# The last down tile in four token groups, and the closing norm's row vectors in PSUM

### Which function is being tuned?

```python
D_MODEL = 1024; SEQ = 512; DEC_BATCH = 8; DEC_SEQ = 4
D_FF = -(-8 * D_MODEL // (3 * 256)) * 256          # 2816
ALPHA = (2 * DEPTH) ** 0.25
...
x = LN(alpha*x + mix);  x = LN(alpha*x + SwiGLU(x))
...
def layer_norm(x, g, b):
    mu = jnp.mean(xf, axis=-1, keepdims=True)
    var = jnp.mean(jnp.square(xf - mu), axis=-1, keepdims=True)
    y = (xf - mu) * lax.rsqrt(var + LN_EPS) * g.astype(jnp.float32) + b.astype(jnp.float32)
```

### Which lines change?

The last down tile is computed in four groups of tokens (`LAST`): 160 (row group 3 and the sample rows), then 128 three times (row groups 0, 1 and 2), into two alternating banks of PSUM. Each group has its residual, turn, copy and statistics. The residual's first pass writes back to its PSUM bank in place of a scratch tile. ScalarE copies the two row vectors of the norm into free PSUM banks (`g_ps`, `b_ps`), and VectorE reads them there. VectorE finishes the sample rows, row groups 0 and 2; ScalarE and GpSimd finish 3 and 1, both whole. The stores follow the new order.

```diff
+        g_ps = main[:, 0:2, :].rearrange("p a n -> p (a n)")
+        b_ps = aux[:, 2:4, :].rearrange("p a n -> p (a n)")
+        LAST = ((3, 3 * P, NT), (0, 0, P), (1, P, 2 * P), (2, 2 * P, 3 * P))
...
-            for n, (j, cols) in enumerate(((1, slice(0, D)), (3, slice(D // 2, D)))):
-                t = r_tok[:, j, cols]
+            for n, j in enumerate((3, 1)):
+                t, cols = r_tok[:, j, :], slice(0, D)
                 pool.wait_ge(row_normed, n + 1)
                 pool.tensor_tensor(t, t, g_row[:, cols], ALU.mult).then_inc(pool_rows, 1)
...
+            act.wait_ge(row_vecs, 32)
+            act.wait_ge(tile_out[0], T_DOWN + KD // 2 + 1)
+            act.activation(g_ps, g_row[:, :], ACT.Copy).then_inc(vecs_copied, 1)
+            act.wait_ge(rows_out, KD - 1)
+            act.activation(b_ps, b_row[:, :], ACT.Copy).then_inc(vecs_copied, 1)
+            for n, (j, c0, c1) in enumerate(LAST):
+                act.wait_ge(rows_turned, KD + n)
+                ins = act.activation(r_tok[:, j, D - P:D], aux[:, 1 - n % 2, 0:P], ACT.Copy)
+                if n == 0:
+                    ins = act.activation(rs_tok[:, D - P:D], aux[0:B * T, 1, P:2 * P], ACT.Copy)
+                ins.then_inc(rows_out, 1)
+                act.wait_ge(bn_var, n + 1)
+                j1 = j + 2 if n == 0 else j + 1
+                act.activation(bn_rs[:, j:j1, 0:1], bn_mv[:, j:j1, 1:2], ACT.Sqrt, bias=EPS).then_inc(bn_std, 1)
+                if n in (0, 2):
+                    act.wait_ge(bn_scale, n + 1)
+                    act.activation(r_tok[:, j, :], r_tok[:, j, :], ACT.Identity, scale=bn_rs[:, j, 0:1],
+                                   bias=bn_rs[:, j, 1:2]).then_inc(row_normed, 1)
...
+            def turn_last(n):
+
+                j, c0, c1 = LAST[n]
+                pe.wait_ge(r_ready, 3 * KD + n)
+                pe.wait_ge(rows_out, KD - 2 + n)
+                mm = pe.transpose(aux[:, 1 - n % 2, 0:P], S[1][:, c0:c0 + P], ident[:, :])
+                if c1 - c0 > P:
+                    mm = pe.transpose(aux[0:B * T, 1, P:2 * P], S[1][:, c0 + P:c1], ident[:, :])
+                mm.then_inc(rows_turned, 1)
...
-            for h in range(2):
+            for n, (j, c0, c1) in enumerate(LAST):
+                bank = main[:, 2 + n % 2, 0:c1 - c0]
+                if n >= 2:
+                    pe.wait_ge(r_ready, 3 * KD + n - 2)
                 k = 0
-                for part, n in enumerate(DOWN_SPLIT):
+                for part, parts_ in enumerate(DOWN_SPLIT):
...
+                    for i in range(parts_):
+                        xh, xl = h_hi(k + i)[:, c0:c1], h_lo[:, k + i, c0:c1]
+                        for t, (w, x) in enumerate(((w_l, xh), (w_h, xl), (w_h, xh))):
+                            mm = pe.matmul(bank, w[:, i, :], x, start=(k + i == 0 and t == 0),
+                                           stop=(k + i == KF - 1 and t == 2))
...
+                            turn_last(n - 1)
+                mm.then_inc(last_done, 1)
+            turn_last(len(LAST) - 1)
...
-                after(link(ve.scalar_tensor_tensor(t, t, bn_mv[0:q, j, 0:1], g_row[0:q, cols],
+                after(link(ve.scalar_tensor_tensor(t, t, bn_mv[0:q, j, 0:1], g_ps[0:q, cols],
                                                    ALU.subtract, ALU.mult)))
-                ve.scalar_tensor_tensor(t, t, bn_rs[0:q, j, 0:1], b_row[0:q, cols], ALU.mult, ALU.add)\
+                ve.scalar_tensor_tensor(t, t, bn_rs[0:q, j, 0:1], b_ps[0:q, cols], ALU.mult, ALU.add)\
                   .then_inc(rows_ready, 1)
...
+            residual_last(1)
+            ve.wait_ge(vecs_copied, 2)
+            finish(rs_tok[:, :], B * T, NTILE, slice(0, D))
+            last_statistics(1, 0, 1)
+            residual_last(2)
             finish(r_tok[:, 0, :], P, 0, slice(0, D))
-            ve.wait_ge(unit_done, U_END)
-            residual_last(1)
-            last_statistics(1, 2, NTILE + 1)
-            finish(r_tok[:, 2, :], P, 2, slice(0, D))
-            finish(rs_tok[:, :], B * T, NTILE, slice(0, D))
-            finish(r_tok[:, 3, 0:D // 2], P, 3, slice(0, D // 2))
+            last_statistics(2, 1, 2)
+            residual_last(3)
+            last_statistics(3, 2, 3)
+            for half in range(2):
+                cols = slice(half * D // 2, (half + 1) * D // 2)
+                finish(r_tok[:, 2, cols], P, 2, cols)
```

More of the change, by code:

```diff
@@ L361, in build @@
         row_normed, rows_ready, pool_rows = sem("row_normed"), sem("rows_ready"), sem("pool_rows")
-        last_half, last_out = sem("last_half"), sem("last_out")
+        last_done, last_out, vecs_copied = sem("last_done"), sem("last_out"), sem("vecs_copied")
         stored = sem("stored")
@@ L488, in _ @@
                     k += n
[L490 to L495, removed]
+            for rdy, cnt, dst, src in (
+                    (rows_ready, 1, o_s, rs_tok[:, :]), (pool_rows, 2, o_x[:, 3, :], r_tok[:, 3, :]),
+                    (rows_ready, 2, o_x[:, 0, :], r_tok[:, 0, :]),
+                    (rows_ready, 3, o_x[:, 2, 0:D // 2], r_tok[:, 2, 0:D // 2]),
+                    (rows_ready, 4, o_x[:, 2, D // 2:D], r_tok[:, 2, D // 2:D]),
+                    (pool_rows, 4, o_x[:, 1, :], r_tok[:, 1, :])):
                 sp.wait_ge(rdy, cnt)
@@ L1404, in _ @@
                 k = 0
-                for part, n in enumerate(DOWN_SPLIT):
+                for part, parts_ in enumerate(DOWN_SPLIT):
                     u = U_END - 3 + part
-                    if h == 0:
+                    if n == 0:
                         pe.wait_ge(w_lo_ready, u + 1)
[L1409 to L1416, removed]
+                    w_h, w_l = w_hi[u % RING], w_lo[u % RING]
+                    for i in range(parts_):
[3 more added lines that the diff above has]
+                                           stop=(k + i == KF - 1 and t == 2))
+                    k += parts_
@@ L1961, in _, with residual_last @@
                     row_statistics(m - 1)
[L1963 to L1969, removed]
+            def residual_last(n):
+                j, c0, c1 = LAST[n]
+                bank = main[:, 2 + n % 2, 0:c1 - c0]
+                ve.wait_ge(last_done, n + 1)
+                ve.scalar_tensor_tensor(bank, x_lo[:, KD - 1, c0:c1].bitcast(F32), ALPHA, bank,
+                                        ALU.mult, ALU.add).then_inc(last_out, 1)
+                ve.wait_ge(last_out, n + 1)
+                ve.scalar_tensor_tensor(S[1][:, c0:c1], x_hi[:, KD - 1, c0:c1].bitcast(F32), ALPHA, bank,
                                         ALU.mult, ALU.add).then_inc(r_ready, 1)
@@ L1993, in finish @@
             def finish(t, q, j, cols):
-                after(link(ve.scalar_tensor_tensor(t, t, bn_mv[0:q, j, 0:1], g_row[0:q, cols],
+                after(link(ve.scalar_tensor_tensor(t, t, bn_mv[0:q, j, 0:1], g_ps[0:q, cols],
                                                    ALU.subtract, ALU.mult)))
-                ve.scalar_tensor_tensor(t, t, bn_rs[0:q, j, 0:1], b_row[0:q, cols], ALU.mult, ALU.add)\
+                ve.scalar_tensor_tensor(t, t, bn_rs[0:q, j, 0:1], b_ps[0:q, cols], ALU.mult, ALU.add)\
                   .then_inc(rows_ready, 1)
             ve.wait_ge(rows_turned, KD - 2)
-            ve.wait_ge(last_half, 1)
             residual_last(0)
@@ L2004, in _ @@
             ve.wait_ge(bn_zero, 1)
-            last_statistics(0, 0, 2)
-            ve.wait_ge(row_vecs, 32)
-            finish(r_tok[:, 0, :], P, 0, slice(0, D))
-            ve.wait_ge(unit_done, U_END)
-            residual_last(1)
-            last_statistics(1, 2, NTILE + 1)
-            finish(r_tok[:, 2, :], P, 2, slice(0, D))
-            finish(rs_tok[:, :], B * T, NTILE, slice(0, D))
-            finish(r_tok[:, 3, 0:D // 2], P, 3, slice(0, D // 2))
+            last_statistics(0, 3, NTILE + 1)
+            residual_last(1)
[3 more added lines that the diff above has]
+            residual_last(2)
+            finish(r_tok[:, 0, :], P, 0, slice(0, D))
+            last_statistics(2, 1, 2)
[4 more added lines that the diff above has]
+                finish(r_tok[:, 2, cols], P, 2, cols)
 N_SMALL = 21
```

### What did one profiled run look like?

How to read it: one execution, slowest core, us unless ns; L and a number is a source line. 1 busy time by engine, 2 the same in 40 slices (tenths; PEclk the granted TensorE clock), 3 DMA queues, 4 the chain that set the end, 5 groups by cost and what they waited for, 6 DMA issues and landing times.

```text
span 986.8 us, 18908 instructions
## 1 busy us (share of the span) xinstructions
PE 944.2 (96%) x7382; PEld 936.1 (95%) x7382; DVE 622.5 (63%) x915; ACT 379.4 (38%) x591; POOL 383.7 (39%) x298
## 2 busy tenths in 40 slices
PE   6979999999999999999999988999999999999993
PEld 5979999999999999999999987999999999999993
DVE  2696979795202888453335877988788788321117
ACT  3423232325637323333322345655555547321211
POOL 3736565647364354444445664000000003443423
PEclk9989999999999999999999997999999999999996
DMA  8523232222322332332233211343343343423202
GB/s 234 151 65 95 85 94 85 85 64 76 95 65 66 96 86 76 93 96 86 75 118 107 65 44 43 87 128 85 98 115 85 97 116 98 139 81 88 68 1 91
DMA packets 166658, 89.34 MB, mean 91 GB/s; under 512 B 4635, under 2 KB 164675, under 8 KB 166610
## 3 DMA queue, kind: packets, MB, share of 16 engines
q1 hardware_dynamic: 164377, 87.75, 31.1%
q10 hardware_dynamic: 2232, 0.92, 0.4%
HBM read 85.49 MB, written 3.17 MB: 90 GB/s over the span
## 4 chain that ended last, share of the span: by engine, by line
PE 81%; DVE 10%; POOL 3%; issue 3%; SPq 2%; ACT 1%; DMA 1%; DVEq 0%; POOLq 0%
PE main L1089 51%; PE main L1311 18%; PE main L1239 4%; PE aux L1311 3%; DVE aux L1545 2%; PE aux L1089 2%; POOL x_lo L625 2%; PE aux L1075 1%; SPq L425 1%; DMA ln_tok<-in_ln_b 1%; POOL acc_q L617 1%; POOL wx_lo L606 1%; DVE glu_pad L1556 0%; DVE aux L1526 0%; SPq L393 0%
## 5 line engine op out<-in xcount | busy, mean ns | idle before, releaser
L528 POOL TENSOR_TENSOR w_lo<-raw,w_hi 128x1024 fp32r<-128x1024 f32 (+1 forms) x128 | 280.6, 2196 | 546.4 <-ACT w_hi L669 544.1
L1089 PE MATMUL main<-x_hi,w_lo 128*128 128x272 f32 x1024 | 213.1, 289 | 7.6 <-DVE dch_pad L1570 6.5
L1089 PE MATMUL main<-x_hi,w_hi 128*128 128x272 f32 x1024 | 212.5, 289 | 0.0
L1089 PE MATMUL main<-x_lo,w_hi 128*128 128x272 f32 x1024 | 211.7, 288 | 0.0
L669 ACT ACTIVATE w_hi<-raw 128x1024 fp32r<-128x1024 f32 x128 | 135.0, 1056 | 144.4 <-PE main L1089 139.8
L1089 PEld LDWEIGHTS main<-x_hi,w_lo 128*128 128x128 f32 x1024 | 161.5, 189 | 8.4 <-issue 6.7
L1089 PEld LDWEIGHTS main<-x_lo,w_hi 128*128 128x128 f32 x1024 | 161.3, 189 | 0.0
L1089 PEld LDWEIGHTS main<-x_hi,w_hi 128*128 128x128 f32 x1024 | 160.4, 189 | 0.0
L1089 PE MATMUL main<-y,w_hi 128*128 128x272 f32 x512 | 84.6, 287 | 0.0
L1545 DVE SCALAR_TENSOR_TENSOR aux<-glu_pad,miscT,aux 128x512 f32<-128x512 f32 x112 | 75.2, 748 | 0.0
L1089 PEld LDWEIGHTS main<-y,w_hi 128*128 128x128 f32 x512 | 72.1, 188 | 0.0
(11 more groups left out here) (363 smaller groups left out, 2165.3 us busy)
## 6 DMA issues: line engine op xcount, KB each, us to landing
raw<-in_w_in SPq DMA_DIRECT2D x64, 512.0 KB, 4.1
raw<-in_w_ff_gate SPq DMA_DIRECT2D x22, 512.0 KB, 4.0
raw<-in_w_ff_up SPq DMA_DIRECT2D x22, 512.0 KB, 5.1
raw<-in_w_branch SPq DMA_DIRECT2D x32, 256.0 KB, 3.5
raw<-in_w_ff_down SPq DMA_DIRECT2D x16, 512.0 KB, 3.9
raw<-in_w_out SPq DMA_DIRECT2D x8, 512.0 KB, 3.8
raw<-in_w_ff_down SPq DMA_DIRECT2D x8, 384.0 KB, 3.3
x_tok<-in_x_prompt SPq DMA_DIRECT2D x4, 512.0 KB, 6.4
```

Source lines behind the costliest of these rows:

```text
L528: pool.tensor_tensor(w_lo[s][:, 0:n, :], raw[s][:, 0:n, :], w_hi[s][:, 0:n, :].bitcast(F32), ALU.subtract).then_inc(w_lo_ready, 1)
L1089: mm = pe.matmul(ps[:, h, :], w[s][:, k, :], x[:, h * HALF:(h + 1) * HALF], start=(first and k == 0 and j == 0), stop=(last and k == n - 1 ...
```

### How long did it take before?

| | before |
|---|---|
| median of 3 runs | 987.01 us (985.88 to 987.18) |
| the profiled execution's own time | 988.56 us |
| its span in the profile | 986.8 us |
| TensorE matmul busy | 944.2 us, 96% |
| VectorE busy | 622.5 us, 63% |
| ScalarE, GpSimd busy | 379.4 us, 383.7 us |
| share of the chain that ended last | TensorE 81%, VectorE 10% |
| granted TensorE clock, mean | 0.98 |

### What was expected?

The prediction took TensorE to bound the last down tile and VectorE to set the tail behind it. From 987.0 us, 14.0 more for TensorE and 8.5 less for the tail gave 992.5 us, range 989 to 998.

### Faster or slower?

The edit cost 0.66% of the run time.

The changed kernel took 993.3 us (median of 14 runs, 987.8 to 995.15), the kernel before, beside it, 985.93 us: a ratio of 1.0066, 95% interval 1.0052 to 1.008. It is slower by about 0.7%. The profiled execution took 989.49 us, at the low end of its runs, and its span was 987.7 us. What follows counts from the tile's first chain piece.

A forecast was written before the change was run, and what follows sets the result against it.

The forecast's parts named there:

- What paces a matmul: Last down tile on TensorE: a load and matmul pair is paced by its weight load, whatever its columns; 0.115 us a matmul.
- a rival in the prediction: Last down tile: matmul time goes with its columns, four groups take 17.4 us, total about 978.5 us; chance of faster 0.11.
- The stage: Last down tile on TensorE: 264 matmuls take 30.4 us, about 31.4 with the turns, so TensorE ends 14.0 us later.
- The tail: Behind the last matmul: 128 tokens left, 2.9 + 3.0 + 2.5, together 8.4 us in place of 16.9, 8.5 gained.
- the last transfer: End of the tail: the last store takes 2.5 us, as in the kernel before.
- ahead of the norm: Tail behind the last matmul: residual, turn, copy and statistics take some 2.9 us, 5.9 before for three row groups.
- two and a quarter row groups: Tail of the kernel before: VectorE works on two and a quarter row groups from 975.8 until 984.3.
- The row vectors: Norm's row vectors in PSUM: VectorE's reads leave the memory shared with GpSimd, mostly in row groups hidden under TensorE; no size.
- The sum: Whole kernel: 987.0 + 14.0 - 8.5 = 992.5 us; chance of slower by over 0.2% 0.85.

### Why was the prediction right, and where it was off?

**The main cause.** The changed kernel is slower, 993.3 us against 985.93, since it computes the last tile in 264 matmuls where the kernel before used 132, and a matmul with full weights (128 columns) took 0.126 us here with 272 token columns and still 0.111 with 160 and with 128: TensorE's stage grew from 17.36 to 30.33 us, at full granted clock and without waits. The shorter tail behind it gave back 6.94 us (16.87 to 9.93). When the changed kernel multiplied its first two groups in one pass, with residuals, turns and norm still in four groups, the stage fell to 24.37 us and the time to 987.95.

**What paces a matmul: right for narrow groups, too broad for wide ones.** The prediction read from the start of the tile before, where the second matmul came 0.12 us after its weight load though the first was issued 0.21 us earlier, that the weight load sets the pace, whatever the token columns. A kernel whose four groups load 128, 96, 64 and 32 weight columns, and so leave out part of the product, all with 128 or 160 moving columns, gave 0.111, 0.085, 0.061 and 0.060 us a matmul, so at 128 and 96 the weight columns set it. But with full weights it was 0.126 us at 272 token columns and 0.133 at 288: there the time went with the token columns, as a rival in the prediction had it for all widths, and lay above the pace of the loads. The Trainium skill, page "TensorE: Matmul & The Clock Gate", section "LDWEIGHTS (loading the stationary operand)", has a load take its columns divided by 1.2 in ns; an estimate from that is 107 for 128 and 80 for 96. The distance between matmuls in the traces, 111 and 85, agrees within 5 ns at these two; the record of one load of 128 columns lasts 0.19 us, overlapping the next. The same page's section "Back-to-back issue gap" puts matmuls with 128 moving columns about 81 ns apart in a stream of load and matmul pairs. This kernel's trace has 111 for full weights, and the measurement decides.

**The stage: right, a little too long.** The estimate was 0.115 us a matmul and the trace has 0.111, so the stage was 30.3 us and not 31.4. The one pair that the estimate rested on, 0.21 us apart at the start of a tile, doesn't give 0.115; that it came so near is in part luck.

**The tail: the term that was mis-sized.** The prediction gave it 8.4 us and it took 9.9. Most of the miss, 1.25 us, is the last transfer, for which the 2.5 us of before was carried over. In the changed kernel the 512 KB of the row group that GpSimd finished at 980.92 are queued behind VectorE's last half, and from VectorE's end it took 3.75 us. With that store moved ahead of the two halves it was 2.5 again, and the tail 8.67. The prediction had GpSimd end just before VectorE, but it ended 3.0 us before, and where its store stands in the queue was left out. The other 0.3 us lie ahead of the norm, 3.2 us where 2.9 were forecast: one small VectorE operation there ended only with GpSimd's pass. The tail before was also misread as two and a quarter row groups; it held one, the sample rows and half of one, in six passes. Nothing in the sum hangs on that.

**The row vectors: fitting for the changed kernel, but untested there.** The prediction said that PSUM would relieve row groups which mostly hide under TensorE anyway. In the trace of the changed kernel the norm's only VectorE passes beside a GpSimd pass are indeed those of the sample rows, under TensorE; no run has the four groups with the row vectors in SBUF. Put into the kernel before alone, the same part cut the tail from 16.87 to 13.54 us (982.34 us in all). So the change joins a part that gains, 3.3 us by the trace, with one that loses: by the stage sums of the traces, 40.26 us with the whole change and 30.90 with the row vectors alone, the rest of it, the four groups above all, costs 9.4. A third part was never run alone: the residual's second pass now reads PSUM in place of a scratch tile in SBUF, and took 0.29 us inside a GpSimd pass, where before it took 1.65 and ended behind one.

**The sum.** Forecast were 14.0 more and 8.5 less, so 992.5 us. The traces show 13.0 more and 6.9 less; two misses of opposite effect on the sum, 1.0 and 1.6, nearly cancel. The time came within 0.8 us of the forecast, but the difference was 7.4 us by the medians and not 5.5: the forecast started from 987.0 us, and the kernel before took 985.93 beside the changed one, so part of the closeness is luck. The medians differ by 1.4 us more than the traces, which no single trace explains: the changed kernel's own runs spread from 987.8 to 995.15.

### What carries over to other kernels?

Before a matmul is split along its moving side, read how far apart matmuls stand and how far apart their weight loads: once the load sets the pace, each further group costs most of a pass of loads (6.0 us here, where 66 loads took 7.3), and a split only pays if it shortens the tail by more than that. Three passes cost 6 us of TensorE less than four here; one wide pass and a single small last group wasn't tried. When work moves to another engine, check where its store stands in the queue, and test the parts of a joined change apart, since one can hide the other's gain.

### What did the runs show of the hardware beyond that?

In the tails of these traces a VectorE operation with both tensors in SBUF waited for the end of a GpSimd pass, however small it was. The one on a single column per partition, 0.16 us while GpSimd was idle, took 0.55 us in the changed kernel and ended at 980.94, as GpSimd's pass ended at 980.92; with the first two groups multiplied in one pass it took 1.93 and ended at 981.49, GpSimd's at 981.48. VectorE's passes with one operand in PSUM ran at 1.26 to 1.28 us beside GpSimd. The Trainium skill, page "SBUF — State Buffer", section "SBUF: two separate sides", has an exclusive lock on a port pair that both engines share, held for the whole instruction, when VectorE has two inputs in SBUF and GpSimd reads SBUF. The same page's section "Who interferes with whom" says that VectorE stays clear of it with at most one input in SBUF, outside its two-port modes. These traces agree.

Under 64 weight columns the pace of matmuls with 128 moving columns no longer fell: 0.061 us at 64 and 0.060 at 32.
